# Two-layer encoder trunk: cross-attention reordered across tiles, three residual buffers, values at 512 columns, feed-forward weights fetched tile by tile

**Profile.** How to read it: one execution, slowest core, us unless ns; L and a number is a source line. 1 busy time by engine, 2 the same in 40 slices (tenths; PEclk the granted TensorE clock), 3 DMA queues, 4 the chain that set the end, 5 groups by cost and what they waited for, 6 DMA issues and landing times.

```text
span 3875.1 us, 51603 instructions; the slowest of 8 cores (3831.7 to 3875.1 us)
## 1 busy us (share of the span) xinstructions
PE 3318.5 (86%) x18184; PEld 1709.4 (44%) x18184; DVE 1438.3 (37%) x2518; ACT 1200.7 (31%) x2346; POOL 239.1 (6%) x190
## 2 busy tenths in 40 slices
PE   2429989887899999999998677675889999999998
PEld 1204545454554444444444343443555444444443
DVE  3513545454552212222213476543552222222222
ACT  1234545443441221111221343332443222232221
POOL 2030000000000000000000132230000000000000
PEclk9669999998999999999998788887999999999999
DMA  7761232358343111110115644448235101111101
GB/s 138 154 196 50 66 92 73 89 146 183 100 121 81 34 44 44 44 44 17 33 39 144 172 147 137 147 116 189 88 131 104 44 1 44 44 44 44 44 1 44
DMA packets 149143, 336.26 MB, mean 87 GB/s; under 512 B 66208, under 2 KB 82720, under 8 KB 141600
## 3 DMA queue, kind: packets, MB, share of 16 engines
q1 hardware_dynamic: 141120, 256.90, 20.8%
q0 software_dynamic: 7776, 76.06, 10.9%
HBM read 256.91 MB, written 115.87 MB: 96 GB/s over the span
## 4 chain that ended last, share of the span: by engine, by line
PE 67%; DMA 11%; DVE 8%; SPq 5%; ACT 4%; issue 3%; DVEq 0%; ACTq 0%; POOL 0%; POOLq 0%
PE ps L525 56%; PE ps L745 5%; SPq L269 4%; DMA xA<-scr_res 2%; PE ps L517 2%; DMA scr_m<-stg 2%; PE ps L672 2%; DMA scr_res<-xA 2%; ACT sq L877 1%; DMA mask<-c_mask 1%; ACT bsh L1015 1%; DMA xB<-scr_res 1%; DVE scr L1552 1%; PE ps L729 1%; DMA yb<-yev 1%
## 5 line engine op out<-in xcount | busy, mean ns | idle before, releaser
L525 PE MATMUL ps<-xn,wgu 128*128 128x512 bf16 x5632 | 1227.0, 379 | 4.0 <-ACT scr L1104 4.0
L525 PEld LDWEIGHTS ps<-xn,wgu 128*128 128x128 bf16 x5632 | 551.3, 98 | 669.5 <-issue 6.6
L1104 ACT ACTIVATE scr<-ps 128x512 f32<-128x512 f32 x352 | 210.0, 597 | 1309.2 <-PE ps L525 1308.5
L525 PE MATMUL ps<-hid,wdn 128*128 128x512 bf16 x2816 | 613.4, 380 | 0.0
L1498 DVE TENSOR_TENSOR hid<-scr,ps 128x512 bf16<-128x512 f32 x352 | 242.0, 688 | 979.0 <-PE ps L525 759.5
L525 PEld LDWEIGHTS ps<-hid,wdn 128*128 128x128 bf16 x2816 | 276.2, 98 | 333.7 <-issue 3.3
L517 PE MATMUL ps<-sq,ones_bf 128*128 128x512 bf16 x448 | 139.2, 397 | 150.6 <-ACT sq L877 135.6
L525 PE MATMUL ps<-xn,l_wi 128*128 128x512 bf16 x1024 | 244.5, 397 | 22.8 <-DVE xn L1187 12.4
L745 PE MATMUL ps<-cpt,cvw 128*128 128x256 bf16 x2048 | 255.7, 291 | 0.0
L745 PEld LDWEIGHTS ps<-cpt,cvw 128*128 128x128 bf16 x2048 | 213.5, 105 | 37.7 <-issue 0.5
L525 PE MATMUL ps<-cm,xn 128*128 128x512 bf16 x1024 | 229.3, 382 | 0.0
(11 more groups left out here) (253 smaller groups left out, 2852.9 us busy)
## 6 DMA issues: line engine op xcount, KB each, us to landing
xA<-scr_res SPq DMA_DIRECT2D x76, 512.0 KB, 6.6
xB<-scr_res SPq DMA_DIRECT2D x76, 512.0 KB, 6.6
scr_res<-xA SPq DMA_DIRECT2D x60, 512.0 KB, 4.4
scr_res<-xB SPq DMA_DIRECT2D x56, 512.0 KB, 4.3
scr_res<-xC SPq DMA_DIRECT2D x44, 512.0 KB, 3.9
wgu<-ffn_gu POOLq DMA_DIRECT2D x22, 1024.0 KB, 42.5
xC<-scr_res SPq DMA_DIRECT2D x40, 512.0 KB, 7.2
wdn<-ffn_dn POOLq DMA_DIRECT2D x8, 1408.0 KB, 31.5
```

The lines of the kernel that those rows point to most:

```text
L525: i = pe.matmul(pb, lhs(k), rhs(k), start=k == 0, stop=k == n - 1)
L1104: a.activation(self.scr[:, hc % 2, :], self.bank_of(("ga", li, u, hc)), AF.Silu).then_inc(A.up(("ev", "ga", li, u, hc)))
```

**Timings so far.**

| what | value |
|---|---|
| time, median of the runs | 3885.17 us |
| profiled execution, its own time | 3876.68 us |
| span of its slowest core | 3875.1 us |
| TensorE busy (PE) | 3318.5 us, 86% |
| VectorE (DVE), ScalarE (ACT), GpSimd (POOL) busy | 1438.3, 1200.7, 239.1 us |
| share of the chain that ended last: PE, DMA, DVE | 67%, 11%, 8% |
| C0, first values to last (from the timeline) | 837.63 to 1145.75 us |
| C1, first values to last (from the timeline) | 2599.03 to 2924.79 us |
| one fetch of gate and up weights, issue to landing, median | 42.5 us |
| one load of a quarter of a tile's residual (512 KB), issue to landing, median | 6.6 us |

**Task.**

```python
D_MODEL = 1024
SEQ = 4096
MEM_LEN = 256
CA_HEADS = 4
CA_HEAD_DIM = D_MODEL // CA_HEADS
FFN_HIDDEN = -(-8 * D_MODEL // (3 * 256)) * 256
...
def cross_attention(xn, memn, wq, wk, wv, wo):
    bn, s, _ = xn.shape
    m = memn.shape[1]
    q = (xn @ wq).reshape(bn, s, CA_HEADS, CA_HEAD_DIM)
    k = (memn @ wk).reshape(bn, m, CA_HEADS, CA_HEAD_DIM)
    v = (memn @ wv).reshape(bn, m, CA_HEADS, CA_HEAD_DIM)
    sc = jnp.einsum('bshd,bmhd->bhsm', q, k).astype(jnp.float32) * (CA_HEAD_DIM ** -0.5)
    p = jax.nn.softmax(sc, axis=-1).astype(v.dtype)
    o = jnp.einsum('bhsm,bmhd->bshd', p, v).reshape(bn, s, D_MODEL)
    return o @ wo
...
def swiglu(xn, wg, wu, wd):
    return (jax.nn.silu(xn @ wg) * (xn @ wu)) @ wd
...
        x = x + cross_attention(rmsnorm(x, ca_norm[i]), rmsnorm(mem, ca_mem_norm[i]),
                                ca_wq[i], ca_wk[i], ca_wv[i], ca_wo[i])
        x = x + swiglu(rmsnorm(x, ffn_norm[i]), ffn_w_gate[i], ffn_w_up[i], ffn_w_down[i])
```

**Change tried.** TensorE's order in a tile becomes: turns of u (all four), scores of u+1, first half of the sums for tile u+2, values of u in one pass of 512 columns with the second half of the sums inside. The softmax weights `cp` get four blocks in two buffers, C0 and C1 turn over three residual buffers, and tile 1's norm is made ahead of the stage. Fetches of gate and up weights wait two by two for the landing of residual tiles 3, 4 and on, and those that overlay `xC` for its last store. The same edit is made in the programs of both layers; it is shown once where the two are alike.

```diff
@@ -41,7 +41,9 @@
     if ps == "C0":
-        return 2 if i == 0 else (i - 1) % 2
+        return (i + 2) % 3
+    if ps == "C1":
+        return i % 3
     if ps == "F0":
@@ -147,9 +149,10 @@
             self.ca = []
-            for li, (o, pt) in enumerate(((88, 141), (0, 132))):
+            for li, (o, pt, q) in enumerate(((88, 141, 137), (0, 132, 144))):
                 self.ca.append((at("cm%d" % li, [128, 8, 1024], BF16, o), at("cvw%d" % li, [128, 8, 1024], BF16, o + 16),
-                                at("ce%d" % li, [128, 2, 1024], F32, o + 32), at("cp%d" % li, [128, 2, 1024], BF16, o + 40),
+                                at("ce%d" % li, [128, 2, 1024], F32, o + 32),
+                                (at("cp%da" % li, [128, 2, 1024], BF16, o + 40), at("cp%db" % li, [128, 2, 1024], BF16, q)),
                                 at("cpt%d" % li, [128, 8, T], BF16, pt)))
@@ -327,9 +330,12 @@
             self.store_x(sp, "C0", u)
-            if 1 <= u:
-                nxt = ("C0", u + 2) if u + 2 < NT else ("F0", u + 2 - NT)
-                self.load_x(sp, nxt[0], nxt[1], ("C0", u))
+            if u + 3 < NT:
+                self.load_x(sp, "C0", u + 3, ("C0", u))
+            elif u == 5:
+                self.load_x(sp, "F0", 0, ("C0", u))
+            elif u == 7:
+                self.load_x(sp, "F0", 1, ("C0", u))
         for u in range(NT):
@@ -344,8 +350,10 @@
             self.store_x(sp, "C1", u)
-            nxt = ("C1", u + 2) if u + 2 < NT else ("F1", u + 2 - NT)
-            self.load_x(sp, nxt[0], nxt[1], ("C1", u))
+            if u + 3 < NT:
+                self.load_x(sp, "C1", u + 3, ("C1", u))
+            elif u >= 6:
+                self.load_x(sp, "F1", u - 6, ("C1", u))
         for u in range(NT):
@@ -384,6 +392,9 @@
                 self.load_r(sp, i + 1)
+        for c in range(4):
+            sp.wait_ge(self.rst[c].s, self.rst[c]["L1", NT - 1])
+        self.load_x(sp, "C1", 2, None)
@@ -438,13 +449,17 @@
         for k in range(11):
+            if k in (2, 4, 6, 8):
+                s = slot("C0", 2 + k // 2)
+                g.wait_ge(self.xin[s][3].s, self.xin[s][3]["C0", 2 + k // 2])
             if k == 9:
                 for c in range(4):
-                    g.wait_ge(self.xst[2][c].s, self.xst[2][c]["C0", 0])
+                    g.wait_ge(self.xst[2][c].s, self.xst[2][c]["C0", 6])
             self.load_gu(g, 0, k)
-        g.wait_ge(P.s, P["cv1", 0, NT - 1, 7])
+        g.wait_ge(P.s, P["cvo", 0, NT - 1, 7])
         for k in range(4):
@@ -477,12 +492,15 @@
         g.wait_ge(P.s, P["gg", NT - 1, 7])
-        for k in (0, 1, 2, 6, 7, 8, 9, 10, 3, 4, 5):
+        for n, k in enumerate((0, 1, 2, 6, 7, 8, 9, 10, 3, 4, 5)):
+            if n in (2, 4, 6):
+                s = slot("C1", 2 + n // 2)
+                g.wait_ge(self.xin[s][3].s, self.xin[s][3]["C1", 2 + n // 2])
             if k == 3:
                 for c in range(4):
-                    g.wait_ge(self.rst[c].s, self.rst[c]["L1", NT - 1])
+                    g.wait_ge(self.xst[2][c].s, self.xst[2][c]["C1", 5])
             self.load_gu(g, 1, k)
-        g.wait_ge(P.s, P["cv1", 1, NT - 1, 7])
+        g.wait_ge(P.s, P["cvo", 1, NT - 1, 7])
         for k in range(4):
@@ -540,10 +558,7 @@
         for u in range(NT):
-            if u > 0:
-                for b in range(4):
-                    self.pe_scores(pe, 0, u, b)
-            self.pe_values(pe, 0, u, ("C0", u + 1) if u + 1 < NT else ("F0", 0))
+            self.pe_cross(pe, 0, u)
         for u in range(NT):
@@ -700,6 +712,8 @@
         for dc in range(8):
+            if i == NT - 1 and dc == 3:
+                self.pe_sums(pe, ("C0", 1), range(8))
             self.group(pe, ("eo", i, dc), "v", lambda k: self.l0_wo[:, k, dc * 128:(dc + 1) * 128],
@@ -713,37 +727,44 @@
                        lambda dc: cm[:, dc, half * 512:(half + 1) * 512], 8, first=first)
-            if (b, half) == (3, 0):
-                self.pe_turn(pe, li, u, 0)
-                self.pe_turn(pe, li, u, 1)
-        if b == 3:
-            self.pe_turn(pe, li, u, 2)
...
         P, V = self.P, self.V
-        cp = self.ca[li][3]
+        cp = self.ca[li][3][b // 2]
         pb = self.open(pe, ("t", li, u, b), "a").bitcast(BF16)
...
-    def pe_values(self, pe, li, u, nxt):
+    def cross_next(self, li, u):
...
+        if u + 2 < NT:
+            return ("C%d" % li, u + 2)
+        return ("F%d" % li, 0) if u == (6 if li == 0 else 7) else None
...
+    def pe_cross(self, pe, li, u):
         P, A = self.P, self.A
         cvw, cpt = self.ca[li][1], self.ca[li][4]
+        for b in range(4):
+            self.pe_turn(pe, li, u, b)
+        if u + 1 < NT:
+            for b in range(4):
+                self.pe_scores(pe, li, u + 1, b)
+        nxt = self.cross_next(li, u)
+        late = u + 1 == NT
+        if nxt is not None and not late:
+            self.pe_sums(pe, nxt, range(0, 4))
         if u == 0:
             pe.wait_ge(self.cvw_in.s, self.cvw_in[li])
-        for h in range(2):
-            pe.wait_ge(A.s, A["ev", "t", li, u, 2 * h + 1])
-            for dc in range(8):
-                if (h, dc) == (0, 4):
-                    self.pe_turn(pe, li, u, 3)
-                    self.pe_sums(pe, nxt, range(8))
-                pb = self.open(pe, ("cv%d" % h, li, u, dc), "v")
-                for hm in range(8):
-                    i = pe.matmul(pb[:, 0:256], cvw[:, hm, dc * 128:(dc + 1) * 128], cpt[:, hm, 256 * h:256 * h + 256], start=hm == 0, stop=hm == 7)
-                i.then_inc(P.up(("cv%d" % h, li, u, dc)))
+        pe.wait_ge(A.s, A["ev", "t", li, u, 3])
+        for dc in range(8):
+            if nxt is not None and not late and dc == 2:
+                self.pe_sums(pe, nxt, range(4, 8))
+            self.group(pe, ("cvo", li, u, dc), "v", lambda hm: cvw[:, hm, dc * 128:(dc + 1) * 128], lambda hm: cpt[:, hm, :], 8)
+        if nxt is not None and late:
+            self.pe_sums(pe, nxt, range(8))
@@ -850,7 +871,7 @@
             pe.wait_ge(self.l1_in["wo"].s, self.l1_in["wo"]["all"])
-        nxt = ("L1", i + 3) if i + 3 < NT else (("C1", 0) if i + 3 == NT else None)
+        nxt = ("L1", i + 3) if i + 3 < NT else (("C1", i + 3 - NT) if i < NT - 1 else None)
         for dc in range(8):
@@ -897,19 +918,15 @@
             self.act_exp(a, 0, 0, b)
+        self.act_squares(a, ("C0", 1), range(8))
+        self.act_rstd(a, ("C0", 1))
         for u in range(NT):
-            if u > 0:
-                for b in range(4):
-                    self.act_exp(a, 0, u, b)
-            self.act_turned(a, 0, u, ("C0", u + 1) if u + 1 < NT else ("F0", 0))
+            self.act_cross(a, 0, u)
         for u in range(NT):
...
         for u in range(NT):
-            if u > 0:
-                for b in range(4):
-                    self.act_exp(a, 1, u, b)
-            self.act_turned(a, 1, u, ("C1", u + 1) if u + 1 < NT else ("F1", 0))
+            self.act_cross(a, 1, u)
         for u in range(NT):
@@ -1058,25 +1075,13 @@
         ce = self.ca[li][2]
-        if b == 3:
-            self.act_exp_half(a, li, u, b, 0)
-            for k in range(2):
-                self.act_turn(a, li, u, k)
-            self.act_exp_half(a, li, u, b, 1)
-            self.act_turn(a, li, u, 2)
-        else:
-            for half in range(2):
-                self.act_exp_half(a, li, u, b, half)
...
-    def act_exp_half(self, a, li, u, b, half):
-        P, V, A = self.P, self.V, self.A
-        ce = self.ca[li][2]
-        pb = self.bank_of(("s", li, u, b, half))
-        a.wait_ge(V.s, V["nm", li, u, b, half])
-        for h in range(2):
-            k = 2 * half + h
-            a.activation(ce[:, b % 2, k * 256:(k + 1) * 256], pb[:, h * 256:(h + 1) * 256], AF.Exp, bias=self.cst[:, 0, b % 2, k:k + 1],
-                         accum_out=self.cst[:, 1, b % 2, k:k + 1]).then_inc(A.up(("ev", "s", li, u, b, half)))
+        for half in range(2):
+            pb = self.bank_of(("s", li, u, b, half))
+            a.wait_ge(V.s, V["nm", li, u, b, half])
+            for h in range(2):
+                k = 2 * half + h
+                a.activation(ce[:, b % 2, k * 256:(k + 1) * 256], pb[:, h * 256:(h + 1) * 256], AF.Exp, bias=self.cst[:, 0, b % 2, k:k + 1],
+                             accum_out=self.cst[:, 1, b % 2, k:k + 1]).then_inc(A.up(("ev", "s", li, u, b, half)))
@@ -1084,14 +1089,23 @@
             a.wait_ge(self.V.s, self.V["ga", NT - 1, 3])
+        elif u > 0 and b == 0:
+            a.wait_ge(P.s, P["cvo", li, u - 1, 7])
         a.activation(cpt[:, :, b * 128:(b + 1) * 128], self.bank_of(("t", li, u, b)).bitcast(BF16).rearrange("p (h n) -> p h n", h=8),
...
-    def act_turned(self, a, li, u, nxt):
-        self.act_squares(a, nxt, range(4))
-        self.act_turn(a, li, u, 3)
-        self.act_squares(a, nxt, range(4, 8))
-        self.act_rstd(a, nxt)
+    def act_cross(self, a, li, u):
+        for b in range(4):
+            self.act_turn(a, li, u, b)
```

(68 more changed lines are left out.)

**Effect.** Run time went down by 3.3%.

The changed kernel took 3760.26 us (median; 3742.4 us at the lowest); its time is 0.9668 of the kernel before, 95% interval 0.9629 to 0.9707. Medians take in executions that something else disturbed, so times are compared by this ratio: it is 129 us of 3884 (114 to 144 by the interval), where the prediction had 88 us, with 3762 us as the lower end of its range. The profiled execution took 3767.2 us, its slowest core 3765.7 us.

What follows compares the result with a forecast made beforehand. The prediction took TensorE to bound both attention stages. Its terms, 45 us (period) + 50 (stage starts) + 5 (turns) - 13 (norm and first feed-forward's start), made about 88 us, so 3796 us, range 3762 to 3836.

Steps and rivals of the forecast that it cites:

- The period: One tile of the attention stages: from 37.72 us to near 34.5, 3.2 us less, about 45 us over 14 periods.
- the 2.35 us wait for the softmax and the 1.7 us of slow values behind it: Within a first-stage tile on TensorE: both go when the values stand between the next tile's scores and turns.
- 1 us more of waits than before at the two halves of the sums: Within each tile, at the sums for the next tile: about 1 us more waiting than before the change.
- a knot: ScalarE, each tile: half the next tile's squares stand ahead of the last block's exponentials; 16 squares take 7.5 us a tile.
- wider values win nothing by columns: Values on TensorE: 256 columns at 0.109 us and 512 at 0.216 us cost the same per column.
- The starts of the stages: Start of both attention stages: third buffer and fetches two per tile leave about 8 us each, win some 50 us.
- the prediction's rival: Weight fetches: 42.5 us is their own duration, eleven end some 130 us late per stage, about 4050 us; slower by over 2% 0.05.
- The 5 us for turns that no longer hold up the output products: Ahead of the first attention stage: output products no longer held up by the turns, about 5 us won.
- The norm ahead of the second feed-forward: After the second stage's last values: the norm comes later, about 10 us in which TensorE has nothing to do.
- The first feed-forward's start: Start of the first feed-forward, after the first attention stage: may lose 3 us.

**Why the prediction was right in its direction and wrong in its size.**

The main cause of the measured outcome: with the scores of the next tile ahead of the values, TensorE no longer waits inside a tile of attention, neither for the softmax nor for the sums, and so it keeps its full clock. The tile fell from 37.72 to 31.62 us, 6.10 us for each of 14 periods or 85 us. The second cause: the weight fetches, spread over the tiles, leave the DMA engines to the residual at the start of each stage, about 45 us. The ends of the stages give some 8 us back.

**The period was sized at 34.5 us and measured 31.62; this is the step that failed.** The prediction let the 2.35 us wait for the softmax and the 1.7 us of slow values behind it go, which they did, and then set 1 us more of waits than before at the two halves of the sums (the sums of squares of the next tile on TensorE). These three steps give 34.67 us, which it took as near 34.5. In the kernel before, the sums with their 0.92 us of idle time took 3.71 us a tile; they now take 2.21 us and wait for nothing. The tile's balance from the two timelines: wait for the softmax 2.35 to 0; values 15.64 to 13.81; sums 3.71 to 2.21; scores and turns 16.02 to 15.60; together 6.10. That is 2.9 us more than the 3.2 us forecast, 2.5 us of it at the sums, and over 14 periods 40 us. The forecast was 88 us (its terms as printed add up to 87) and the measured gain 129, 114 to 144 by its interval; that the 40 us fit the difference of 41 so closely is chance, since the other terms missed by some us each, both ways.

The reason given was that half of ScalarE's squares stand ahead of the last block's exponentials. ScalarE's timeline in the changed kernel shows them in time: TensorE came to these sums at 942.20 us.

```profile
940.28 0.47 ACT L1083 ACTIVATE ce<-ps,cst 128x256 f32<-128x256 f32 x1 [1.19 <-DVE cst L1470]
940.66 0.19 ACT L1083 ACTIVATION_READ_ACCUMULATOR ce<-ps,cst 128x1 f32 x1
940.75 0.47 ACT L1083 ACTIVATE ce<-ps,cst 128x256 f32<-128x256 f32 x1
941.11 0.20 ACT L1083 ACTIVATION_READ_ACCUMULATOR ce<-ps,cst 128x1 f32 x1
941.20 2.18 ACT L898 ACTIVATE sq<-xA 128x512 bf16<-128x512 f32 x4
943.28 0.47 ACT L1083 ACTIVATE ce<-ps,cst 128x256 f32<-128x256 f32 x1
```

The squares begin 1 us before TensorE asks for them and come at 0.55 us each, about as fast as the four matmuls take them (1.70 us there, 1.03 at the least). The last exponentials can come later, since the whole of the values lies between them and the turns that need them. With only these four squares moved behind the last exponentials, TensorE waited about 2.9 us a tile, the tile lasted 35.1 to 37.3 us and the kernel took 0.9816 of the time before instead of 0.9668. What I took for a knot is what unties it.

**Order, width or buffers.** That wider values win nothing by columns was right: with the values in two halves again and all else kept, the time was 0.9669 of the kernel before, the same as with one pass, and the tile lasted 31.8 to 32.0 us. The Trainium skill (TensorE: Matmul & The Clock Gate, "Wait — 56ns, not 53.3ns?") gives a warm matmul as its columns over 2.4 GHz plus about 2.5 ns; the trace agrees, with 0.109 us for 256 columns and 0.216 us for 512. With the order alone undone, width, three buffers and fetches kept, TensorE waited 1.97 us for the squares and about 2.3 us for the copies of the turns, the tile mostly lasted 38.6 to 41.1 us, and the time was 0.9907 of the kernel before: without the order the rest doesn't shorten the tile.

**The starts of the stages were sized about right, in part by luck.** The prediction gave some 50 us to a third buffer and later fetches together, with about 8 us left at each start. Beyond its regular tiles, C0 had 25.9 us at its start and now has 14.4; C1 had 43.7 us and now has 10.7; 44.5 us won. But with nothing but the fetches changed in the kernel before, still with two buffers, the long waits were gone, and the two stages were 68.6 us shorter (61 us with the medians of the cores); with the fetches all at once in the changed kernel, 28.2 and 23.1 us of waits stood at the starts and the time rose by 36 us. So the fetches emptied the starts and the third buffer didn't do it by itself. What is left is there because the new order asks for tile 2's residual right behind the scores of tile 1, while the first two fetches, which nothing holds, still run: with these two held as well, the waits of 10.93 us in C0 and of 6.06 and 1.36 us in C1 went to none, on every core. The parts of the change don't add up: the fetches alone won 68.6 us in the stages and all of it together 121.9.

The mechanism is told by the times from issue to landing (medians over the first 107 us of C0): with eleven fetches issued at once, the 512 KB pieces of the residual landed after 30.9 us in one buffer and 18.5 in the other, and with the fetches spread out, four of them in this stretch, after 13.2 and 6.2 us. The Trainium skill (DMA: Bandwidth & Descriptors, "Queues, rings and completion order") says that a DMA engine takes turns between the queues that have work, packet by packet; the trace agrees in so far as both queues were slow at once, the fetches 36.5 us together and 13.3 us when spread. The same times settle the prediction's rival, that 42.5 us were a fetch's own duration and the feed-forward would start 130 us late: over the whole changed kernel a fetch landed after 14.6 us (median), and no wait of that kind came.

**The smaller terms.** The 5 us for turns that no longer hold up the output products did not come. TensorE waited 14.14 us for a transfer at that place instead:

```profile
831.02 1.86 PE L543 MATMUL ps<-ga,l_wo 128*128 128x512 bf16 x4 [14.14 <-DMA bs<-bsh]
```

From the last convolution to the first output product are 41.32 us where they had been 39.67, and the convolution itself took the 1.6 us more (9.83 us instead of 8.20): the turns had stood in the shade of this transfer. The norm ahead of the second feed-forward, which now comes after the last values of C1, was to leave TensorE with nothing to do for about 10 us; it left 0.22 and 2.63 us:

```profile
2790.07 15.66 PE L543 MATMUL ps<-cpt,cvw 128*128 128x512 bf16 x64 [2.83 <-ACT cpt L1094]
2805.57 1.03 PE L535 MATMUL ps<-sq,ones_bf 128*128 128x512 bf16 x4
2806.82 1.93 PE L535 MATMUL ps<-sq,ones_bf 128*128 128x512 bf16 x4 [0.22 <-ACT sq L898]
2811.38 14.00 PE L543 MATMUL ps<-xn,wgu 128*128 128x512 bf16 x46 [2.63 <-DVE xn L1201]
```

The last two tiles of C1 took 55.5 us and those of C0, where this norm isn't late, 51.9, so it cost 3.6 us. The rest of the 8 us at the ends the prediction had left out: the last tile of each stage has no scores of a next tile to put behind its turns, so TensorE waits 2.83 us for their copies, and the values take 15.50 us instead of 13.81. The first feed-forward's start, forecast to lose 3 us, is open: the slowest core had waited 4.0 us there and now waits none, but three other cores of the same profile wait 2.6 to 7.8 us.

What stays open: the third buffer and the second buffer of softmax weights were not taken out of the changed kernel by themselves, nor was the order tried without them, so their own worth under the new order is not shown, only that they don't shorten the tile without it and that the third buffer doesn't empty the starts.

**What to carry to other kernels.**

Before counting an added instruction on a helper engine as a wait, ask when its consumer comes: what is moved ahead of it costs only if what it pushes back is needed sooner, and here the pushed exponentials had the whole of the values' 13.8 us to spare. Put an independent matmul block between the producer of a softmax and its consumer, and count each wait that goes with the slow matmuls behind it: 2.35 us of waiting cost 4 us. Where a long list of prefetches shares the DMA engines with small loads that the next step needs, tie it to their landings, the first of the list too: here this took the waits at the starts away.

**What the hardware showed that I had not expected.**

- Short waits can cost the clock. Behind 2.35 us of idle time the granted clock of the next 5.2 us was 0.67, and 32 matmuls of 256 columns took 5.16 us instead of 3.50; behind 0.92 us of idle time, 96 matmuls ran at the full 0.109 us each. Length alone doesn't decide it: with the order undone, a wait of 2.14 us, some 5 us behind one of 1.97, was followed by values at the full clock (13.81 us), and in the next tile one of 2.53 us, also behind one of 1.97, by values that took 15.50 us. The Trainium skill (TensorE: Matmul & The Clock Gate, "What's actually happening") has two states of the clock, 1.2 and 2.4 GHz; the rows show no more than a mixture of the two.
- Reading back the accumulator of an exponential (0.19 to 0.20 us) costs next to nothing in a row of them: activations of 0.47 us began 0.45 to 0.47 us after one another with such a read between. Adding the two rows up makes ScalarE look 3 us busier a tile than it is, for 16 of them.
